# One-hot matmuls put the expert blocks' outputs into x, in place of a scatter to DRAM

**Profile.** The page is one execution under the profiler, slowest core; times in us unless marked ns, Lnnn a source line. Parts: engine busy times, 40 slices in busy tenths (PEclk is TensorE's granted clock), DMA queues, the critical chain, the costliest instruction groups (busy, mean ns, idle before and its releaser), DMA issues. The chain is left out here.

```text
span 1678.1 us, 38818 instructions
## 1 busy us (share of the span) xinstructions
PE 1441.4 (86%) x16208; PEld 937.4 (56%) x16209; DVE 493.3 (29%) x1197; ACT 458.6 (27%) x802; POOL 355.8 (21%) x291
## 2 busy tenths in 40 slices
PE   7999999999988889877688599989998887789882
PEld 6868678686645455434344388556554543455451
DVE  4222112221342122111021589943421221112124
ACT  4242422424312222221122332154122221122222
POOL 3434244342101011000001255511010100011100
PEclk9999999999999999989898799999999998999996
DMA  9212122121579999999999521036399999999995
GB/s 364 101 51 100 51 101 101 51 100 50 241 326 429 428 429 426 429 429 428 428 428 427 206 101 51 10 141 254 120 427 428 428 428 428 429 428 429 428 428 214
DMA packets 39319, 473.81 MB, mean 282 GB/s; under 512 B 6396, under 2 KB 6604, under 8 KB 10848
## 3 DMA queue, kind: packets, MB, share of 16 engines
q1 hardware_dynamic: 34512, 464.42, 66.3%
q0 software_dynamic: 4608, 8.41, 1.3%
q10 hardware_dynamic: 144, 0.17, 0.0%
HBM read 462.48 MB, written 14.68 MB: 284 GB/s over the span
## 5 line engine op out<-in xcount | busy, mean ns | idle before, releaser
L797 PE MATMUL ps<-ring,hgT 128*32 128x256 f32 x4160 | 259.9, 401 | 88.6 <-DMA ring<-w_gu 65.9
L433 POOL TENSOR_TENSOR w_lo<-ring,w_hi 128x512 fp32r<-128x512 f32 x176 | 236.4, 1346 | 368.5 <-ACT w_hi L509 365.6
L448 POOL DMA_INDIRECT y_dram<-area_c,idx_s x96 | 94.4, 984 | 762.8 <-ACT area_c L546 736.0
L797 PEld LDWEIGHTS ps<-ring,hgT 128*32 128x32 f32 x4160 | 144.1, 114 | 196.0 <-DMA ring<-w_gu 78.3
L509 ACT CAST w_hi<-ring 128x512 fp32r<-128x512 f32 x176 | 108.8, 623 | 346.5 <-PE ps L698 346.3
L1132 DVE TENSOR_TENSOR a_e<-sg_e,ps 128x128 f32<-128x128 f32 x94 | 27.1, 288 | 586.0 <-ACT sg_e L541 586.0
L738 PE MATMUL ps<-area_a,block_rows 128*32 128x256 f32 x3136 | 196.5, 392 | 2.3 <-DVE block_rows L1010 2.3
L738 PEld LDWEIGHTS ps<-area_a,block_rows 128*32 128x32 f32 x3136 | 111.7, 115 | 73.4 <-issue 17.2
L810 PE MATMUL ps<-ring,aT_e 128*32 128x256 f32 x2080 | 125.7, 382 | 16.3 <-DMA ring<-w_down 7.4
L541 ACT ACT_TABLE_LOAD x94 | 120.6, 1283 | 32.3 <-DVE wts L1126 30.7
L696 PE MATMUL ps<-w_hi,hT_hi 128*128 128x512 f32 x320 | 125.0, 391 | 2.9 <-DVE hT_lo L1311 2.9
(11 more groups left out here) (205 smaller groups left out, 1748.4 us busy)
## 6 DMA issues: line engine op xcount, KB each, us to landing
ring<-w_gu SPq DMA_DIRECT2D x88, 2048.0 KB, 31.4
ring<-w_down SPq DMA_DIRECT2D x44, 2048.0 KB, 34.4
area_c<-w_gu SPq DMA_DIRECT2D x20, 2048.0 KB, 30.9
area_b<-w_gu SPq DMA_DIRECT2D x20, 2048.0 KB, 34.4
hT<-w_down SPq DMA_DIRECT2D x20, 2048.0 KB, 35.1
ring<-w_pw SPq DMA_DIRECT2D x6, 2048.0 KB, 11.6
ring<-w_qk SPq DMA_DIRECT2D x4, 2048.0 KB, 8.9
ring<-w_v SPq DMA_DIRECT2D x4, 2048.0 KB, 7.9
```

What stands on the lines that cost most here:

```text
L433: nc.gpsimd.tensor_tensor(w_lo[:, place, :], ring[:, s, at:at + 512], w_hi[:, place, :].bitcast(F32), ALU.subtract).then_inc(lo_ready, 1)
L448: pool.indirect_dma_start(y_dram[l], bass.IndirectOffsetOnAxis(ap=idx_s[:, b:b + 1].bitcast(U32), axis=0), y_out[:, b, :], None, bounds_ch ...
L797: last = nc.tensor.matmul(ps[32 * g:32 * g + 32, 2, 0:256], hgT[:, n * (KT // 2) + k, :], gate_up[n][:, k, :, g * P:(g + 1) * P], start=(n ...
```

**Old kernel.**

- Median of three runs: 1678.91 us
- Profiled execution: its own time, its span: 1679.98 us, 1678.1 us
- Busy share of the span: PE 86%, DVE 29%, ACT 27%, POOL 21%
- Blocks in both layers: 94 (46 in the first, 48 in the second)
- Weights and all else read from HBM: 462.48 MB
- Scatters (L448): 96, 8.41 MB through the software queue, 1.3% of the DMA engines' span

**Task.**

```
xb = x_pad[buf_tok].reshape(n_blocks, MOE_BLOCK, D)
def run_block(args):
    xblk, e = args
    return (jax.nn.silu(xblk @ w_gate[e]) * (xblk @ w_up[e])) @ w_down[e]
yb = lax.map(run_block, (xb, blk_e)).reshape(P, D)
out = jax.ops.segment_sum(yb * buf_w[:, None], buf_tok, num_segments=N + 1)[:N]
```

**Patch.** The scatter, the reading back and the buffers in DRAM are gone. ScalarE and VectorE scale a block's output by the routing weights and split it into a rounded and a remaining part in fp32r; GpSimd compares a row of token numbers with the tokens of the block, which gives a one-hot matrix; TensorE multiplies this with both parts, in four row groups, and VectorE adds the four 128-token tiles from PSUM to x. The output of block t-1 is put during block t: the first half between the halves of the gate and up product, the second behind the transpose. The routing weights are computed earlier. In two of three experts of the loop the first block's number stays in a register. The core of the diff:

```diff
-                sp.wait_ge(rows_out[l], 1)
-                for i in range(NT):
-                    sp.dma_start(ytile[i], y_dram[l].rearrange("(t r) c -> t (r c)", r=8)[i * P:(i + 1) * P, :]) \
-                        .then_inc(y_loaded[l][i], 16)
...
-                steps = pool.value_load(cum[0:1, NE + 1:NE + 2], min_val=NE // GRP - 1, max_val=NBLK // GRP - 2)
-                with pool.Fori(0, steps) as g:
-                    pool.tensor_copy(idx_s[:, :], idx[:, bass.ds(GRP * g, GRP)]).then_inc(idx_copied[l], 1)
-                    pool.wait_ge(idx_copied[l], g + 1)
-                    for b in range(GRP):
-                        pool.wait_ge(y_ready[l], GRP * g + (b + 1))
-                        pool.nop(nofuse=True)
-                        scatter(b)
-                        if b == GRP - 2:
-                            pool.wait_ge(scattered_lo[l], 8 * GRP * g + 8 * GRP)
-                            pool.sem_inc(y_free[l], GRP // 2)
-                    pool.wait_ge(scattered_hi[l], 8 * GRP * g + 8 * GRP)
-                    pool.sem_inc(y_free[l], GRP // 2)
-                pool.tensor_copy(idx_s[:, :], idx[:, bass.ds(GRP * steps, GRP)]).then_inc(idx_copied[l], 1)
-                pool.wait_ge(idx_copied[l], steps + 1)
-                for b in range(GRP):
-                    pool.wait_ge(y_ready[l], GRP * steps + (b + 1))
+                pool.wait_ge(tok_loaded[l], 16)
+                total = pool.value_load(cum[0:1, NE:NE + 1], min_val=NE, max_val=NBLK - 1)
+                with pool.Fori(0, total) as t:
+                    pool.wait_ge(tok_hot[l], t + 1)
                     pool.nop(nofuse=True)
-                    scatter(b)
-                pool.wait_ge(scattered_lo[l], 8 * GRP * steps + 8 * GRP)
-                pool.wait_ge(scattered_hi[l], 8 * GRP * steps + 8 * GRP)
-                pool.wait_ge(pick_mm[l], total + 2)
-                pool.sem_inc(rows_out[l], 1)
+                    pool.tensor_copy(slot_now[:, :], slots[:, bass.ds(t, 1)]).then_inc(slot_known[l], 1)
+                    pool.wait_ge(slot_known[l], t + 1)
+                    pool.wait_ge(second_mm[l], t + 1)
+                    pool.nop(nofuse=True)
+                    nc.gpsimd.tensor_scalar(slot_tok[:, :], tok_number, slot_now[:, 0:1], None,
+                                            ALU.is_equal).then_inc(tok_hot[l], 1)
...
                     act.wait_ge(y_mm[l], t + 1)
-                    act.wait_ge(y_free[l], t + 1)
-                    nc.scalar.copy(area_c[:, bass.ds((t % GRP) * QW + 4096, QW)], ps[:, 4, 0:QW]) \
-                        .then_inc(y_ready[l], 1)
-                act.wait_ge(y_ready[l], total)
-                act.sem_inc(y_ready[l], GRP)
...
-                pick_rows(l, 1)
                 pe.wait_ge(spread_ready[l], 1)
                 for j in range(8):
-                    last = nc.tensor.matmul(ps[:, 7, 0:NBLK], slot_hot_r[:, j, :], block_hot_r[:, j, :],
-                                            start=(j == 0), stop=(j == 7))
+                    last = nc.tensor.matmul(ps[:, 7, 0:3 * NBLK].rearrange("p (q b) -> p q b", q=3), slot_hot_r[:, j, :],
+                                            block_hot_r[:, :, j, :], start=(j == 0), stop=(j == 7))
...
+            def put_rows(half, bank, done):
+                for i in range(2):
+                    cols = slice((2 * half + i) * P, (2 * half + i + 1) * P)
+                    for n, part in enumerate((y_hi, y_lo)):
+                        for g in range(4):
+                            rows = slice(32 * g, 32 * g + 32)
+                            last = nc.tensor.matmul(ps[:, bank + g, i * QW:(i + 1) * QW], slot_tok[rows, cols],
+                                                    part[rows, :], start=(i == 0 and n == 0), stop=(i == 1 and n == 1),
+                                                    tile_position=(32 * g, 0))
+                last.then_inc(done, 1)
...
                     last.then_inc(done[l], 1)
-                pick_rows(l, t + 2)
+                    if n == 0:
+                        pe.wait_ge(y_split[l], t + 1)
+                        pe.wait_ge(tok_hot[l], t + 1)
+                        pe.wait_ge(added[l], 4 * t + 4)
+                        put_rows(0, 4, first_mm[l])
+                pick_rows(l, t + 1)
                 pe.wait_ge(act_ready[l], t + 1)
                 nc.tensor.transpose(ps[:, 3, 0:P], a_e[:, :], ident).then_inc(t2_mm[l], 1)
+                pe.wait_ge(added[l], 4 * t + 6)
+                put_rows(1, 4, second_mm[l])
                 turn_block(l, t + 1)
                 pe.wait_ge(aT_ready[l], t + 1)
                 pe.wait_ge(slot_loaded[s_down], 16 * turn + (expert_base(l, s_down) + 16))
                 for k in range(4):
                     for g in range(4):
-                        last = nc.tensor.matmul(ps[32 * g:32 * g + 32, 4, 0:256], aT_e[:, k * BLK:(k + 1) * BLK],
+                        last = nc.tensor.matmul(ps[32 * g:32 * g + 32, 3, P:P + QW], aT_e[:, k * BLK:(k + 1) * BLK],
                                                 down[:, k, g * 256:(g + 1) * 256],
...
-                        first = pe.value_load(cum[0:1, bass.ds(DEPTH * turn + n, 1)], min_val=0, max_val=NBLK - 2)
+                        if n == 0:
+                            first = pe.value_load(cum[0:1, bass.ds(DEPTH * turn, 1)], min_val=0, max_val=NBLK - 2)
+                        else:
+                            first = after
...
+                total = pe.value_load(cum[0:1, NE:NE + 1], min_val=NE, max_val=NBLK - 1)
+                pe.wait_ge(y_split[l], total + 1)
+                pe.wait_ge(tok_hot[l], total + 1)
+                pe.wait_ge(added[l], 4 * total + 4)
+                put_rows(0, 0, first_mm[l])
+                put_rows(1, 4, second_mm[l])
...
+            def add_tile(i, bank):
+                return V.tensor_tensor(x[:, i, :].rearrange("p (g c) -> p g c", g=4),
+                                       x[:, i, :].rearrange("p (g c) -> p g c", g=4),
+                                       ps[:, bank:bank + 4, i % 2 * QW:(i % 2 + 1) * QW], ALU.add)
+            def expert_blocks(l, gain, n):
                 total = dve.value_load(cum[0:1, NE:NE + 1], min_val=NE, max_val=NBLK - 1)
                 with dve.Fori(0, total) as t:
+                    dve.wait_ge(first_mm[l], t + 1)
+                    add_tile(0, 4).then_inc(added[l], 1)
+                    add_tile(1, 4).then_inc(added[l], 1)
                     dve.wait_ge(silu_ready[l], t + 1)
                     V.tensor_tensor(a_e[:, :], sg_e[:, :], ps[:, 2, P:2 * P], ALU.mult).then_inc(act_ready[l], 1)
-                    dve.wait_ge(gu_mm[l], t + 1)
+                    stage(l, t + 1)
+                    dve.wait_ge(second_mm[l], t + 1)
+                    add_tile(2, 4).then_inc(added[l], 1)
                     turned_block(l, t + 1, gain)
-                    stage(l, t + 2)
-                    know_rows(l, t + 3)
-            def combine(l, n):
-                dve.wait_ge(wts_ready[l], 1)
+                    add_tile(3, 4).then_inc(added[l], 1)
+                    dve.wait_ge(y_rounded[l], t + 1)
+                    V.scalar_tensor_tensor(out=y_lo[:, :], in0=ps[:, 3, P:P + QW],
+                                           scalar=slots[:, bass.ds(t + NBLK, 1)], in1=y_hi[:, :].bitcast(F32),
+                                           op0=ALU.mult, op1=ALU.subtract).then_inc(y_split[l], 1)
+                    know_rows(l, t + 2)
+                if l == 1:
+                    dve.wait_ge(gfin_loaded, 16)
                 for i in range(NT):
-                    dve.wait_ge(y_loaded[l][i], 16)
-                    for k in range(2):
-                        ins = V.scalar_tensor_tensor(out=x[:, i, :], in0=ytile[i][:, k * D:(k + 1) * D],
-                                                     scalar=wts[:, k, i:i + 1], in1=x[:, i, :],
-                                                     op0=ALU.mult, op1=ALU.add)
-                        if k == 0:
-                            link.done(ins)
-                    ins.then_inc(combined, 1)
-                    if i > 0:
-                        scale_norm(n, [i - 1])
-                scale_norm(n, [NT - 1])
+                    if i % 2 == 0:
+                        dve.wait_ge(second_mm[l] if i else first_mm[l], total + 1)
+                    dve.wait_ge(added[l], 4 * total + (i + 1))
+                    add_tile(i, 4 if i > 1 else 0).then_inc(combined, 1)
+                    if i > 1:
+                        scale_norm(n, [i - 2])
+                scale_norm(n, [NT - 2, NT - 1])
```

More of the change, by code:

```diff
@@ L93, in program @@
 def program(nc, x_in, pos_in, const_in, decay_in, par_in, w_qk, w_v, w_g, w_out, w_pw1, w_pw2, b_pw2,
-            w_router, b_router, w_gu0, w_gu1, w_down, g_final, out):
+            w_router, b_router, w_gu0, w_gu1, w_down, g_final, tok_in, out):
     with ExitStack() as ctx:
@@ L131, in program @@
         cum = sb("cum", [P, NE + 2], I32)
```

(117 more changed lines are left out.)

2 lines of the change are left out of this document (removed).

**Predicted.** Weights' transfers bound the expert stages before; TensorE would outlast them after. Adding 93 us in the second layer and 79 us in the first, less 20 us for the ends, gave about 150 us more: 1830 us, range 1650 to 1865.

**After the run.** Change in run time: -1.8%.

The changed kernel takes 1648.29 us (1646.21 to 1651.53, four runs) against 1678.99 us for the kernel before; the ratio is 0.9815, with a 95% interval of 0.9803 to 0.9827.

What follows compares the result with a forecast made beforehand.

Steps and rivals of the forecast that it cites:

- the transfers bound the stages: Expert stages before the change: weights' transfers fill the DMA engines (share 1.01), TensorE busy 209 of 260 us.
- 32 weight loads of 128 columns: Matmuls added per block: each has its own weight load at 0.121 us, 3.9 us if loads set the pace.
- a block then takes 11.3 us: Expert stages: 11.3 us per block, 11.75 at a new expert; second layer 93 us longer, first 79 us.
- some 0.4 us of the put fills a pause: Behind the transpose in each block: some 0.4 us of the added 3.9 us fits into a pause.
- the saved ends: Behind each layer's last block: path to the first sum and half of eight sums go, 10 us saved per layer.
- the scatters' traffic: Expert stages: taking this traffic away is worth at most some 10 us per layer while transfers bound it.
- the register saves 0.2 us per expert: TensorE's block loop: the register saves perhaps 0.2 us per expert.
- VectorE's sums fit beside TensorE: Each block: four added sums on VectorE, some 1.25 us each, fit beside TensorE's work.
- loads of different row groups overlapping: Strongest counter-case: four matmuls take 0.21 us, block near 9.4 us, 1655 us; faster by over 0.2% had chance 0.25.

**Why the prediction was wrong.**

The kernel got faster because the round trip through DRAM is gone, and the put that takes its place costs 1.4 us per block, most of which fits into time in which TensorE had waited for weights. With the scatters and the reading back taken out of the kernel before and nothing put in, the median fell by 34.3 us, from 1679.90 to 1645.65 us; with the whole change it fell by 30.7 us, from 1678.99 to 1648.29 us. Of the 33.9 us between the spans of the profiled executions before and after the change, 26.7 us lie behind the two expert stages. Of these, 16.0 us came with the round trip alone taken out; the other 10.7 us came only with the whole change, which has half the sums there. In the two stages together the changed kernel takes 12.2 us more than the one without round trip and put.

- **That the transfers bound the stages, with TensorE not far behind:** right. TensorE waited 54.7 us for weights in the second stage, and 4.9 us are left.
- **That 32 weight loads of 128 columns cost 3.9 us per block, one after another at 0.121 us:** this is the step that failed, and it carried the whole forecast. The price of one load was about right, but it was taken from a product whose weights fill all 128 rows, so that no two of its loads can stand in different row groups. A load in a 32-row group took 0.11 us too: with all 16 of a half put in one row group the loads started every 0.11 us and the half lasted 1.90 us. Spread over four row groups they run side by side, and the half lasted 0.59 us with the same 64 moving columns and 0.67 us with all 256. The put costs 1.4 us per block. The Trainium skill, in "TensorE: Matmul & The Clock Gate", section "LDWEIGHTS (loading the stationary operand)", says that a load's time follows its columns and not its rows; its formula gives 107 ns for 128 columns, an estimate. The 0.11 us here agrees. The same page of the Trainium skill, in "Part 3: Packing small matmuls — row/col tiling", lets matmuls and loads in different row groups overlap; the 0.67 us agrees with that.
- **That a block then takes 11.3 us and TensorE outlasts the transfers:** wrong by the term above; a block took 9.2 us. With the loads held in one row group a block did take 11.61 us, and the first stage 568.9 us instead of 449.3 us. So loads one after another would have made TensorE outlast the transfers, as was forecast; this kernel does not pay for them.
- **That some 0.4 us of the put fills a pause:** right in kind, too large. The kernel before had 0.21 us of wait for ScalarE's copy there; from the transpose of the gathered rows to the down product it took 0.60 us and takes 0.37 us now, so some 0.2 us were filled. With all else the block grew by 1.36 to 1.39 us.
- **That the saved ends are worth 10 us per layer:** right in kind, too small. They gave 14.6 and 12.1 us. With the round trip taken out of the kernel before, they gave 8.1 and 7.9 us. The other 6.5 and 4.2 us came only with the whole change, which has four sums in place of eight there, but also computes the routing weights earlier; no run takes these apart.
- **That the scatters' traffic is worth some 10 us per layer:** about right. Without the round trip the kernel before got 11.7 us shorter in the first stage and 7.2 us in the second (with 49 blocks instead of 48), 18.9 us together; 8.41 MB at 428 GB/s would be 19.7 us, an estimate. The changed kernel is 6.4 us shorter in the first stage and 0.3 us in the second. In the second its weights' stream is 12 us shorter, but it starts 4.8 us later in the stage, and TensorE ends some 7 us later behind it.
- **That the register saves 0.2 us per expert:** too small as time of TensorE, about right as time of the kernel. With both bounds loaded TensorE was idle 0.47 us more for each of 40 experts, and the kernel took 1659.13 us, 10.8 us more by the medians and 7.3 us by the profiled executions, which is 0.18 to 0.27 us each.
- **That VectorE's sums fit beside TensorE:** right: TensorE's waits in the second stage name no VectorE. But the order matters. With the first half put ahead of the gate and up product TensorE stood 1.41 us in each block until VectorE had written the remaining part of the output, and the kernel took 1739.31 us.

The prediction named the mechanism that happened, loads of different row groups overlapping, with 1655 us, and gave any gain over 0.2% a chance of 0.25. It came out 7 us faster than that: the ends gave 26.7 us where 20 us were forecast, a block took 9.2 us and not 9.4 us, and four matmuls followed each other after 0.12 us and not 0.21 us.

The trace of the kernel before bore on the choice, and the prediction did not look there. A product of the convolution runs in four row groups and four column groups, in squares of 32 rows and 32 columns:

```profile
1048.05 0.23 PEld L918 LDWEIGHTS ps<-area_b,area_a 32*32 32x32 f32 x32 [0.35 <-issue]
```

Here 32 loads took 0.23 us, 0.007 us each, a seventeenth of the 0.121 us that the forecast went by; that each has 32 columns and not 128 does not account for so much. The row does not part row groups from column groups, but it speaks against 32 loads in a line.

**What to carry to other kernels.**

A weight load of 128 columns took 0.11 us from 32 rows and 0.12 us from 128. So do not price it by its rows, and before adding up many, ask in how many row groups loads run at once: four groups took 128 columns each in the time of one. Before new work is put on an engine that waits, add up what it waits in that stage: here 54.7 us of waits in one stage made room for most of 48 puts of 1.4 us, and almost nothing was left, so that another 0.47 us per expert or 1.4 us per block showed in the time. A trip through DRAM behind a stage's last piece is a cost of its own, apart from its traffic in the stage: here 16.0 us behind two stages and 18.9 us in them.

**What the hardware showed that was not expected.**

TensorE does not need matmuls of different row groups to be neighbours in its list. With the 16 matmuls listed group by group a half put took 0.70 us instead of 0.67 us, and in the trace four matmuls on the output's rounded part start within 0.05 us, then four on the remaining part, though the list gives each group in turn both parts twice. With the same order of list, but all 16 in one row group, the two parts alternate in the trace as they do in the list. So matmuls of different row groups started out of the list's order. The Trainium skill, in "TensorE: Matmul & The Clock Gate", section "Part 3: Packing small matmuls — row/col tiling", says that matmuls start and end strictly in the order of the program; here the measurement differs, and it decides.

A matmul's moving columns hardly mattered beside its load: in the four row groups, four matmuls of 256 columns followed each other every 0.12 us, and four of 64 columns every 0.11 us.
